# Residual written by identity products, shift added behind the gather, one bias on VectorE, last scatter moved

## What was changed

- The product that put the bias of third 1 into PSUM is left out. The first product of that third starts the bank instead, and VectorE adds the bank to the bias row, behind its scan work; the row buffer of that third is cleared at the start, and the bias rows are loaded behind the inputs. ScalarE's copy of the sum goes.
- The gate row alone is broadcast over the partitions, 1,024 columns where it was 2,048. Its load and that of the shift in column form stand behind the first of the last modulation loads.
- `rows` multiplies by the norm only; ScalarE adds the shift when it takes the gathered rows out of PSUM, as the bias of an activation, so in two pieces per bank where it was one copy.
- The residual is written into PSUM by four products with the identity on TensorE, between the gate products and the counts, in place of two copies on ScalarE.
- In the last four experts the second scatter stands ahead of the last `gate_up`, and the last half of the last gate and up weights is loaded in two quarters.

```diff
@@ sync
             sp.dma_start(vt[:, :], columns).then_inc(S("vec_in"), 16)
-            sp.dma_start(modrow[0:97:32], b_mod_rows...).then_inc(S("bmod_in"), 16)
...
             sp.dma_start(BC, ssm_bc).then_inc(S("bc_in"), 16)
+            sp.wait_ge(S("consts_set"), 3)
+            sp.dma_start(modrow[0:97:32], b_mod_rows...).then_inc(S("bmod_in"), 16)
...
             last_third(3, 0)
-            sp.wait_ge(S("mod1_row"), 16)
-            sp.dma_start(ra[:, 6144:8192], row_dram[0:1].broadcast_to([P, 2048])).then_inc(S("g1_in"), 16)
-            sp.dma_start(sh2c, row_dram[0, D:2 * D].rearrange("(p k) -> p k", k=KD)).then_inc(S("sh2c_in"), 16)
             sp.wait_ge(S("pool_mm"), 2)
             gu_load(sp, 0, 0, 0, "up")
             for j in range(4):
                 sp.wait_ge(S("mod2_used"), 2 * j + 2)
                 last_third(j, 1)
+                if j == 0:
+                    sp.wait_ge(S("mod1_row"), 16)
+                    sp.dma_start(g1b, row_dram[0:1, 0:D].broadcast_to([P, D])).then_inc(S("g1_in"), 16)
+                    sp.dma_start(sh2c, row_dram[0, D:2 * D].rearrange("(p k) -> p k", k=KD)).then_inc(S("sh2c_in"), 16)
...
-            sp.wait_ge(S("outs_started"), NT)
+            sp.wait_ge(S("outs_started"), 1)
...
+                        if last and b == 1 and half == 1:
+                            gu_quarters(sp, b, (4 * i + 2 + b) % NE)
@@ new
+        def gu_quarters(eng, b, e):
+            for c, done in ((4, f"gu_in{b}1"), (6, "gu_early")):
+                at = slice(F * c, F * c + 2 * F)
+                for dst, src in ((Wg, w_gate), (Wu, w_up)):
+                    eng.dma_start(dst[b].rearrange("p k f -> p (k f)")[:, at],
+                                  src[0, e].rearrange("(p k) f -> p (k f)", k=KD)[:, at]).then_inc(S(done), 16)
@@ tensor, mod_chunk
-                if k == 0:
+                if k == 0 and r == 0:
                     pe.wait_ge(S("bmod_in"), 16)
...
-                                   start=False, stop=(k == KD - 1))
+                                   start=(r == 1 and k == 0), stop=(k == KD - 1))
@@ tensor
             gate_product().then_inc(S("gate_mm"), 1)
+            for n in range(4):
+                mm = pe.matmul(ps[:, n, :], ident, x2[:, n // 2, 512 * (n % 2):512 * (n % 2) + 512], start=True, stop=False,
+                               skip_group_check=True)
+            mm.then_inc(S("outs_started"), 1)
@@ tensor, gate_up
+                    if last and k == 6:
+                        pe.wait_ge(S("gu_early"), 64)
@@ tensor, four
+                if last:
+                    scatter(1)
-                gate_up(i, 3)
+                gate_up(i, 3, last=last)
                 turn_hidden(i, 2)
                 turn_hidden(i, 3)
-                if not first:
+                if not (first or last):
                     scatter(1)
@@ scalar
-            mod_rows(1, 6)
...
-            for t in range(NT):
-                act.copy(ps[:, 2 * t:2 * t + 2, :]..., x2[:, t, :]).then_inc(S("outs_started"), 1)
...
-                act.copy(xm[:, 2 * r:2 * r + 2], ps[:, GATHER[r], :]...).then_inc(S("xm_ready"), 1)
+                for k in (2 * r, 2 * r + 1):
+                    mm = act.activation(xm[:, k], ps[:, GATHER[r], 256 * (k % 2):256 * (k % 2) + 256]...,
+                                        ACT.Identity, bias=sh2c[:, k:k + 1])
+                mm.then_inc(S("xm_ready"), 1)
@@ vector
+            dve.memset(modrow[:, 1, :], 0.0).then_inc(S("consts_set"), 1)
...
+            dve.wait_ge(S("mod_used"), 2 * KD)
+            tt(modrow[:, 1, :], modrow[:, 1, :], ps[:, 6, :], ALU.add).then_inc(S("modrow"), 1)
             dve.wait_ge(S("window_mm"), 1)
             dve.wait_ge(S("hp_ready"), 1)
@@ vector, rows
-                dve.scalar_tensor_tensor(h2P[:, t, ks]..., hn[t]..., rstd2[:, t:t + 1], sh2b..., ALU.mult, ALU.add)
+                dve.tensor_scalar(h2P[:, t, ks]..., hn[t]..., rstd2[:, t:t + 1], None, ALU.mult)
```

More of the change, by code:

```diff
@@ L170, in hybrid_block @@
         g1b = ra[:, 6144:7168]
-        sh2b = ra[:, 7168:8192]
         gffb = ra[:, 4096:5120]
@@ L288, in _ @@
             sp.dma_start(vt[:, :], columns).then_inc(S("vec_in"), 16)
-            sp.dma_start(modrow[0:97:32], b_mod_rows.rearrange("j (r n) -> j r n", r=3)).then_inc(S("bmod_in"), 16)
             sp.dma_start(cst[:, :], consts).then_inc(S("cst_in"), 16)
@@ L296, in _ @@
             sp.dma_start(BC, ssm_bc).then_inc(S("bc_in"), 16)
+            sp.wait_ge(S("consts_set"), 3)
+            sp.dma_start(modrow[0:97:32], b_mod_rows.rearrange("j (r n) -> j r n", r=3)).then_inc(S("bmod_in"), 16)
             for k in range(KD):
@@ L385, in _, with second_two @@
             down_load(sp, lambda j: j, 1, (2,))
-            def second_two(i):
+            def second_two(i, last=False):
                 for b in range(2):
@@ L391, in second_two @@
                         sp.wait_ge(S("gu_half"), 8 * i + 2 * b + half + 1)
-                        gu_load(sp, b, (4 * i + 2 + b) % NE, half)
+                        if last and b == 1 and half == 1:
+                            gu_quarters(sp, b, (4 * i + 2 + b) % NE)
+                        else:
+                            gu_load(sp, b, (4 * i + 2 + b) % NE, half)
             def downs(i, half):
@@ L433, in _ @@
             down_load_one(sp, last_down, 0, (0, 1), "down_one0")
-            second_two(last_four)
+            second_two(last_four, True)
             down_load_one(sp, last_down, 0, (2, 3), "down_one0")
@@ L915, in _, with gate_up @@
             gather(1)
-            def gate_up(i, j, early_half=False):
+            def gate_up(i, j, early_half=False, last=False):
                 b = j % 2
@@ L1017, in _ @@
             four(0, False, True)
-            pe.wait_ge(S("outs_started"), NT)
             pe.wait_ge(S("passes_ready"), 1)
@@ L1209, in _ @@
             act.copy(g2b, ps[:, 6:8, :].rearrange("p a n -> p (a n)")).then_inc(S("g2_ready"), 1)
-            for t in range(NT):
-                act.copy(ps[:, 2 * t:2 * t + 2, :].rearrange("p a n -> p (a n)"), x2[:, t, :]).then_inc(S("outs_started"), 1)
             GATHER = (6, 7, 5, 6)
@@ L1216, in take_gathered @@
                 act.wait_ge(S("gather_mm"), n + r + 1)
-                act.copy(xm[:, 2 * r:2 * r + 2], ps[:, GATHER[r], :].rearrange("p (k e s) -> p k e s", k=2, e=4)).then_inc(S("xm_ready"), 1)
+                for k in (2 * r, 2 * r + 1):
+                    mm = act.activation(xm[:, k], ps[:, GATHER[r], 256 * (k % 2):256 * (k % 2) + 256].rearrange("p (e s) -> p e s", e=4),
+                                        ACT.Identity, bias=sh2c[:, k:k + 1])
+                mm.then_inc(S("xm_ready"), 1)
             def take_gate_up(i, j):
@@ L1529, in rows @@
                 dve.wait_ge(S("rstd2_ready"), t + 1)
-                dve.scalar_tensor_tensor(h2P[:, t, ks].rearrange("p k q -> p q k"), hn[t].rearrange("p (q k) -> p q k", k=KD)[:, :, ks],
-                                         rstd2[:, t:t + 1], sh2b.rearrange("p (q k) -> p q k", k=KD)[:, :, ks],
-                                         ALU.mult, ALU.add).then_inc(S("h2_rows"), 1)
+                dve.tensor_scalar(h2P[:, t, ks].rearrange("p k q -> p q k"), hn[t].rearrange("p (q k) -> p q k", k=KD)[:, :, ks],
+                                  rstd2[:, t:t + 1], None, ALU.mult).then_inc(S("h2_rows"), 1)
             def scaled(t, at, n):
```

## The computation

```python
mod_x = silu(c) @ w_mod + b_mod            # 6 rows of 1024
x_sh1, x_sc1, x_g1, x_sh2, x_sc2, x_g2 = split(mod_x, 6)
hx = rmsnorm(x, g_mix) * (1 + x_sc1) + x_sh1
...
x = x + x_g1 * (concat([pool_x, ssm_x]) @ w_out)
hx2 = rmsnorm(x, g_ffn) * (1 + x_sc2) + x_sh2
eidx, gate = route(hx2, w_router, b_router)        # top 2 of 32 experts, in one group
y = moe(hx2, eidx, gate, w_gate, w_up, w_down)     # hid = silu(h @ w_gate[e]) * (h @ w_up[e]); hid @ w_down[e]
x = x + x_g2 * y
return rmsnorm(x, g_final)
```

## Where the time went without the edit

| | before |
|---|---|
| median of 3 runs | 639.44 us (636.99 to 640.97) |
| the profiled execution: time, span | 638.94 us, 637.0 us |
| TensorE busy | 577.5 us (91%) |
| VectorE busy, ScalarE busy | 198.2 us, 137.2 us |
| DMA traffic | 246.94 MB, mean 388 GB/s |
| chain that ended last | PE 68%, DMA 23%, DVE 3%, ACT 3% |

### One profiled run, no edit

One profiled execution on the slowest core, in us unless ns is written; L12 is line 12 of the kernel. 1 busy time (PEld: TensorE's weight loads), 2 busy tenths in 40 slices (PEclk: granted clock), 3 DMA queues, 4 the chain that ended last, 5 costly groups with the idle time before them and its releaser, 6 DMA issues.

```text
span 637.0 us, 9413 instructions
## 1 busy us (share of the span) xinstructions
PE 577.5 (91%) x3798; PEld 244.4 (38%) x3798; DVE 198.2 (31%) x435; ACT 137.2 (22%) x240; POOL 52.6 (8%) x103
## 2 busy tenths in 40 slices
PE   1999999999698997999999899979969997999996
PEld 0455564566442342333334233323423342334331
DVE  7998699969800020010002001000200020010003
ACT  8661351041312120101112020201110111102112
POOL 3895000012000000000000000000000000000001
PEclk9999999999799999999999899989998998999999
DMA  8996387999999899999999999999999999999992
GB/s 330 420 399 265 111 335 269 387 412 419 422 420 421 322 424 422 421 422 389 425 422 422 421 423 422 422 421 423 422 422 421 422 422 422 422 423 417 418 401 82
DMA packets 43498, 246.94 MB, mean 388 GB/s; under 512 B 4664, under 2 KB 7368, under 8 KB 17616
## 3 DMA queue, kind: packets, MB, share of 16 engines
q1 hardware_dynamic: 41960, 243.93, 93.7%
q10 hardware_dynamic: 1160, 1.59, 0.7%
q0 software_dynamic: 352, 1.07, 0.5%
HBM read 244.46 MB, written 2.11 MB: 387 GB/s over the span
## 4 chain that ended last, share of the span: by engine, by line
PE 68%; DMA 23%; DVE 3%; ACT 3%; issue 1%; SPq 1%; POOL 0%; POOLq 0%; DVEq 0%
PE ps L935 24%; DMA wts<-in_w_up 19%; PE ps L986 17%; PE ps L902 5%; DMA wts<-in_w_mod 4%; PE ps L670 4%; PE ps L908 2%; PE ps L683 2%; PE ps L769 2%; PE ps L565 2%; ACT ra L1222 1%; PE ps L703 1%; PE ps L951 1%; PE ps L824 1%; DVE rc L1282 1%
## 5 line engine op out<-in xcount | busy, mean ns | idle before, releaser
L935 PE MATMUL ps<-wts,ra 128*64 128x512 f32 x504 | 234.0, 616 | 25.4 <-DMA wts<-in_w_up 25.4
L936 PE MATMUL ps<-wts,ra 128*64 128x512 f32 x504 | 234.0, 616 | 0.0
L935 PEld LDWEIGHTS ps<-wts,ra 128*64 128x64 f32 x504 | 67.9, 141 | 170.4 <-issue 132.4
L986 PE MATMUL ps<-wts,ra 128*32 128x512 f32 x512 | 111.6, 593 | 0.7 <-DVE ra L1282 0.7
L986 PE MATMUL ps<-rc,ra 128*32 128x512 f32 x512 | 111.6, 593 | 0.0
L1282 DVE TENSOR_TENSOR ra<-ra,ps 128x256 f32<-128x256 f32 x32 | 13.5, 421 | 261.3 <-ACT ra L1228 261.3
L1222 ACT COPY ra<-ps 128x512 f32<-128x512 f32 x32 | 33.5, 1048 | 219.1 <-PE ps L936 219.1
L936 PEld LDWEIGHTS ps<-wts,ra 128*64 128x64 f32 x504 | 67.9, 141 | 0.0
L986 PEld LDWEIGHTS ps<-wts,ra 128*32 128x32 f32 x512 | 29.1, 110 | 74.1 <-issue 73.1
L1282 DVE TENSOR_TENSOR cb<-ps,ra 128x512 f32<-128x512 f32 x32 | 22.1, 692 | 102.7 <-PE ps L986 102.7
L1217 ACT COPY ra<-ps 128x512 f32<-128x512 f32 x32 | 18.8, 586 | 146.2 <-PE ps L902 146.2
(11 more groups left out here) (241 smaller groups left out, 523.5 us busy)
## 6 DMA issues: line engine op xcount, KB each, us to landing
wts<-in_w_up SPq DMA_DIRECT2D x63, 1024.0 KB, 16.7
wts<-in_w_gate SPq DMA_DIRECT2D x63, 1024.0 KB, 15.2
rc<-in_w_down SPq DMA_DIRECT2D x28, 1024.0 KB, 21.1
wts<-in_w_down SPq DMA_DIRECT2D x28, 1024.0 KB, 17.2
wts<-in_w_mod SPq DMA_DIRECT2D x17, 1024.0 KB, 13.8
r<-in_w_mod SPq DMA_DIRECT2D x5, 1024.0 KB, 10.4
wts<-in_w_out SPq DMA_DIRECT2D x2, 2048.0 KB, 11.4
wts<-in_w_down SPq DMA_DIRECT2D x6, 512.0 KB, 16.7
```

Of the source, the lines that this page charges most:

```text
L935: pe.matmul(ps[0:64, 4 + b, :], st, gate_k, start=(k == 0), stop=(k == KD - 1))
L936: mm = pe.matmul(ps[64:128, 4 + b, :], st, up_k, start=(k == 0), stop=(k == KD - 1))
L986: mm = pe.matmul(ps[32 * j:32 * j + 32, BANKS[n], :], hid[:, j, f, SLOTS * t:SLOTS * t + SLOTS], Wd[j][:, f, 512 * h:512 * h + 512], start ...
```

## A guess before measuring

From about 120 us the weight transfers were taken to pace the kernel. An earlier stream with the smaller broadcast gains 2.2 us, the tail costs 0.5 and two-piece gathered rows 0.2: 1.5 us less, 637.9 us, range 634.8 to 640.5.

## Timing with the edit

Run time went up by 1.2%.

| | before | after |
|---|---|---|
| median | 639.13 us (636.99 to 640.97, 4 runs) | 646.35 us (645.04 to 648.20, 4 runs) |
| the profiled execution: time, span | 638.94 us, 637.0 us | 646.25 us, 644.5 us |
| TensorE busy | 577.5 us | 578.6 us |
| ScalarE busy | 137.2 us | 142.8 us |
| DMA traffic | 246.94 MB at 388 GB/s | 246.43 MB at 382 GB/s |

The ratio of after to before is 1.0116, with a 95% interval of 1.0076 to 1.0157: slower by 1.2%, clear of the noise, as the interval does not hold 1. The bytes fell by the 0.5 MB of the smaller broadcast and TensorE's busy time rose by only 1.1 us, so most of the 7 us has to be new idle time of TensorE.

A forecast was written before the change was run, and what follows sets the result against it.

The forecast's parts named there:

- The step that failed: Ahead of the experts: the second bias product, 0.99 us, drops out of TensorE's chain; VectorE now also has the bias sum.
- The strongest way to the other side: Gate and shift row goes out behind VectorE's scan, SyncE stands, weight stream starts 2 us later: 641.5 us; no own chance.
- The clock in the gathers: First gathers: identity products keep TensorE busy, 1.98 us for a warm pair against 3.75, experts begin another 1.8 us earlier.
- What the earlier start of the weight stream is worth at the end: Ahead of the experts: the stream takes only part of 1.0 and 1.8 us; 2.2 us gained with the smaller broadcast.
- The hole in the stream: Weight transfers at 215 to 220 us: the hole, where the share falls to 0.59, stays.
- The tail: Last experts: moved scatter fills TensorE's 0.40 us wait for weights but uncovers the hidden rows' way; costs 0.5 us.
- The open stretch: In the tail: about 0.9 us of the hidden rows' way over ScalarE and VectorE lies open once the scatter moves.
- The gathered rows in two pieces: Gathered rows taken in two pieces cost 0.2 us in all.

The follow-up runs named there:

- the bias back: The changed kernel with the bias product back on TensorE and ScalarE copying the sum itself, the rest of the change kept: 638.10 us, ratio 1.0000.

## Review

### Why the prediction was wrong

It said 637.9 us with a range up to 640.5, 1.5 us less than before; the kernel took 646.35 us, slower by 1.2%.

**The step that failed** is the one on the bias sum, which the change moves from TensorE and ScalarE to VectorE. The prediction counted the bias product as time saved on TensorE, and the sum as more work on VectorE, for which the loads around it wait; it priced ScalarE's wait for the sum at nothing, without a reason. It asked who needs the row, not who stands in line behind the one that waits for it. ScalarE does: its store of the row waits for VectorE's sum, and behind the store in its instruction stream come the four copies that the output product of TensorE needs. Before, ScalarE copied the sum itself at 109.6 us and waited for TensorE alone. After, it stood until VectorE had ended its scan work at 117 us.

**The main cause** is therefore that wait in ScalarE's order. TensorE idled 8.9 us for the copies, in a place where it had not waited at all, and its clock fell to 0.50 of full speed, so that the 18 products behind took 10.06 us in place of 7.92. It had come to the place about 1.9 us earlier, so they ended 9.1 us late. An idle stretch of 1.4 us that TensorE had in the small products behind them before is not there after, for a cause that stays open, and the loads that wait for the end of this group went out 7.4 us late. With ScalarE's four copies put ahead of the wait, and nothing else altered, the changed kernel took 637.47 us (0.9997 of before, 0.998 to 1.0014). With a wait for the end of VectorE's scan put ahead of the four copies in the kernel before, and nothing else, that kernel took 645.38 us (1.0127, 1.0096 to 1.0157). The Trainium skill, in "TensorE: Matmul & The Clock Gate", section "Architectural detail: the array is 16× 32×32, not 1× 128×128", says that "ACT/DVE are strict FIFO". The trace of the kernel after agrees: the copies began 0.05 us after the store of the row had been issued, some 9 us after their input was complete.

**The strongest way to the other side** was named near the cause, and with the wrong engine. The prediction had a row of gate and shift that goes out only behind VectorE's scan, with SyncE standing for it, at 641.5 us. The row did go out late, but SyncE waited 2.7 us for it where it had waited 4.1, and in the kernel with the copies first the row is just as late and nothing is lost. SyncE's costly wait was the one for TensorE's products, 9.7 us against 1.8.

**The clock in the gathers** was read rightly as a mechanism: the prediction had the identity products keep TensorE busy and the first gathers take 1.8 us less. With these products alone put into the kernel before, they fill TensorE's 3.45 us of idle time, the clock stays at 1.00 and the first gathers take 2.02 us instead of 3.75. In the whole change the same happens, and it gave back 1.7 us of the delay. The Trainium skill, in "TensorE: Matmul & The Clock Gate", section "Part 1: The HAM clock gate (the "warmup" mystery)", names two states, 1.2 and 2.4 GHz, and the windows of this case show both, at 0.50 and 1.00. What I did not do was to apply this to the wait that the change adds.

**What the earlier start of the weight stream is worth at the end** was put at 2.2 us, and is not seen. With the identity products alone the ratio was 0.9993 (0.9978 to 1.0007). With ScalarE's copies put first the whole change gave 0.9997 (0.998 to 1.0014). The latter is a change of -1.3 to +0.9 us of 638, which does not hold the 1.5 us less that were forecast, if only just. So the term looks too large even without the wait; by how much the intervals do not tell. In the profiled execution of the kernel with the copies first, the first reload of weights was 5.2 us earlier than before (173.19 against 178.38 us), the first down products 3.1 us (209.71 against 212.76), the last ones 2.6 us, the span 1.8 us. So less and less of a lead is left towards the end. The hole in the stream, kept by forecast, was there: a share of 0.77 from 215 to 220 us, where it was 0.59.

**The tail** was forecast to cost 0.5 us, and the sum had no term for what comes behind the down products. From the down products of the group before the last to those of the last it took 53.6 us in all three kernels with the new tail, and 53.26, 53.46 and 53.74 us in three with the old one. So there is no difference that stands out of the scatter. The open stretch is there, about as foretold: TensorE waits 0.7 us for the last hidden rows. The gathered rows in two pieces take ScalarE 0.94 us a bank, two pieces of 0.471, where one copy took 0.59, and TensorE starts 0.1 to 0.2 us later behind each pair. The prediction gave 0.2 us for this in all; no run sets apart what it costs at the end.

### What to carry to other kernels

When an instruction is given a new producer, read on in the stream of the engine that waits for it: everything behind it inherits the wait, whether it needs the value or not. Compare the time at which the new producer comes to it in its own queue with the time at which the old one was done; here VectorE ended its scan at about 118 us and ScalarE its copy of the sum at 110.2, both legible in the trace of before. And where a stall takes TensorE out of work for long, price the slow clock behind it too, here 2.1 us on top of 8.9.

### What the runs showed that I had not expected

In the profiled executions, one of each kernel, the three kernels with the new last loads take longer from the last VectorE instruction to the end of the span: 4.4 us after, 4.3 us with ScalarE reordered, 4.4 us with the bias back, against 3.5 us before and 3.6 us with the identity products alone. In two of them SyncE takes a good microsecond longer to issue the last two stores:

SyncE in the timeline of after and, below, of before; the same two stores; the second number is the time of issue.

```profile
639.75 1.96 SPq L289 DMA_DIRECT2D out_x<-ra  x2
```

```profile
633.10 0.85 SPq L282 DMA_DIRECT2D out_x<-ra  x2
```

With the bias back the issue takes 0.84 us and the stores land later instead. These 0.7 to 0.9 us are part of the 7.5 us of span; no run here isolates their cause, and it stays open. They also eat some of what the kernel with ScalarE's copies first had gained by its last down products.
